# First tiles loaded in order of use, gated outputs bank by bank, keys evicted by ScalarE, attention steps joined

## What was changed

- Start: `x` and the first weight units are loaded in smaller pieces, in alternation; only the gain columns of the parameters are loaded first. The first unit is split in halves; the four first units are used one after the other (units 2 and 3 were interleaved); the squares for the first norm are interleaved with the next splits.
- GLA output: the second bank is waited for just before it is used. The last split of a GLA round is moved ahead on both engines, and the logs of the gates are divided in two steps.
- MLA: the keys `kn` are copied out of PSUM by ScalarE (VectorE before). Scores 2 and 3 come before transposes 0 and 1, and outputs 0 and 1 before transposes 2 and 3. Each head has an `att` bank of its own. The gating and the high parts of the outputs move to the end of the round. One split of the rope keys moves ahead of the normed latents.

```diff
-            load_x(0)
-            sp.dma_start(raw[:, 0, :], stream_in[0, :, 0:UNIT]).then_inc(first_loaded, 16)
-            load_x(1)
-            sp.dma_start(raw[:, 1, :], stream_in[1, :, 0:UNIT]).then_inc(raw_ready[0], 16)
-            load_x(2)
-            load_x(3)
-            sp.dma_start(raw[:, 2:4, :], stream_in[0:2, :, UNIT:2 * UNIT].rearrange("u p n -> p u n"))\
-                .then_inc(raw_ready[1], 16)
+            sp.dma_start(x[:, 0:2, :], x_in[:, 0:2, :]).then_inc(x_begun, 16)
+            sp.dma_start(raw[:, 0, 0:half_unit], stream_in[0, :, 0:half_unit]).then_inc(first_loaded[0], 16)
+            sp.dma_start(x[:, 2:4, :], x_in[:, 2:4, :]).then_inc(x_loaded[0], 16)
+            sp.dma_start(raw[:, 0, half_unit:UNIT], stream_in[0, :, half_unit:UNIT])\
+                .then_inc(first_loaded[1], 16)
+            sp.dma_start(x[:, 4:8, :], x_in[:, 4:8, :]).then_inc(x_loaded[1], 16)
+            sp.dma_start(raw[:, 1, :], stream_in[1, :, 0:UNIT]).then_inc(raw_ready[0], 16)
+            sp.dma_start(x[:, 8:12, :], x_in[:, 8:12, :]).then_inc(x_loaded[2], 16)
+            sp.dma_start(raw[:, 2, :], stream_in[0, :, UNIT:2 * UNIT]).then_inc(third_loaded, 16)
+            sp.dma_start(x[:, 12:16, :], x_in[:, 12:16, :]).then_inc(x_loaded[3], 16)
+            sp.dma_start(raw[:, 3, :], stream_in[1, :, UNIT:2 * UNIT]).then_inc(raw_ready[1], 16)
+            sp.dma_start(par[:, KT:N_PARAMS], params_in[:, KT:N_PARAMS]).then_inc(loaded, 16)
...
-            act.dma_start(par[:, :], params_in).then_inc(loaded, 16)
+            act.dma_start(par[:, 0:KT], params_in[:, 0:KT]).then_inc(gain_loaded, 16)
...
-            first_outputs = [bank(m, "glaout", 0, 0)[:, 0:T] for m in range(2)]
+            first_outputs = [acc[m][:, 0:T] for m in range(2)]
             for heads in (range(G_HEADS - 1), (G_HEADS - 1,)):
                 for m in range(2):
+                    if 0 in heads:
+                        bank(m, "glaout", 0, 0)
...
-                pe.wait_ge(ptr_ready, FREE + 4 * i + max(n - 1, 0))
+                pe.wait_ge(aout_ready, FREE + 4 * i)
                 for t, (at, width) in enumerate(((0, P), (P, T))):
                     tt = slice(t * P, (t + 1) * P)
-                    o = att[n % 2][:, at:at + width]
+                    o = att[n][:, at:at + width]
...
-                transposes(i, 0)
-                transposes(i, 1)
-                feature_tile("mla", i, 10, 0, 3, n_hi, n_lo)
-
-                pe.wait_ge(tok_taken, FREE + 2 * count(3, "mla", i, 1))
-                outputs(i, 0)
-                outputs(i, 1)
                 taken(pe, 1, "mla", i, 1)
                 taken(pe, 0, "mla", i, 2)
                 scores(i, 2)
                 scores(i, 3)
+                transposes(i, 0)
+                transposes(i, 1)
+                feature_tile("mla", i, 10, 0, 3, n_hi, n_lo)
                 feature_tile("mla", i, 12, 1, 3, n_hi, n_lo)
+
+                pe.wait_ge(tok_taken, FREE + 2 * count(3, "mla", i, 1))
+                outputs(i, 0)
+                outputs(i, 1)
                 transposes(i, 2)
                 transposes(i, 3)
...
-                    if j in (2, 4):
+                    if j in (2, 3, 4, 5):
                         n = j // 2 - 1
                         unit_is_done("mla", i, j)
-                        nc.scalar.activation(qn[:, 2 * n:2 * n + 2, :], acc[1][:, :], ACT.Copy)\
-                            .then_inc(acc_taken[1], 1)
+                        b = 1 - j % 2
+                        nc.scalar.activation((kn, qn)[b][:, 2 * n:2 * n + 2, :], acc[b][:, :], ACT.Copy)\
+                            .then_inc(acc_taken[b], 1)
...
-                    if j in (3, 5):
-                        n = j // 2 - 1
-                        unit_is_done("mla", i, j)
-                        nc.vector.tensor_copy(kn[:, 2 * n:2 * n + 2, :], acc[0][:, :])\
-                            .then_inc(acc_taken[0], 1)
...
-                    if j in (6, 12):
-                        first = 2 * (j // 12)
+                    if j in (6, 10):
+                        first = 2 * (j // 10)
```

More of the change, by code:

```diff
@@ L356, in program @@
         x_loaded = [sem(f"x_loaded{g}") for g in range(KT // 4)]
-        first_loaded = sem("first_loaded")
+        gain_loaded = sem("gain_loaded")
+        x_begun = sem("x_begun")
+        first_loaded = [sem(f"first_loaded{n}") for n in range(2)]
+        third_loaded = sem("third_loaded")
+        first_hi_ready = sem("first_hi_ready")
+        first_lo_ready = sem("first_lo_ready")
         msum_added = sem("msum_added")
@@ L573, in _ @@
         def _(sp):
-            def load_x(g):
-                sp.dma_start(x[:, 4 * g:4 * g + 4, :], x_in[:, 4 * g:4 * g + 4, :]).then_inc(x_loaded[g], 16)
-            load_x(0)
-            sp.dma_start(raw[:, 0, :], stream_in[0, :, 0:UNIT]).then_inc(first_loaded, 16)
-            load_x(1)
-            sp.dma_start(raw[:, 1, :], stream_in[1, :, 0:UNIT]).then_inc(raw_ready[0], 16)
-            load_x(2)
-            load_x(3)
-            sp.dma_start(raw[:, 2:4, :], stream_in[0:2, :, UNIT:2 * UNIT].rearrange("u p n -> p u n"))\
-                .then_inc(raw_ready[1], 16)
+            half_unit = UNIT // 2
+            sp.dma_start(x[:, 0:2, :], x_in[:, 0:2, :]).then_inc(x_begun, 16)
[4 more added lines that the diff above has]
+            sp.dma_start(x[:, 4:8, :], x_in[:, 4:8, :]).then_inc(x_loaded[1], 16)
+            sp.dma_start(raw[:, 1, :], stream_in[1, :, 0:UNIT]).then_inc(raw_ready[0], 16)
+            sp.dma_start(x[:, 8:12, :], x_in[:, 8:12, :]).then_inc(x_loaded[2], 16)
[3 more added lines that the diff above has]
+            sp.dma_start(par[:, KT:N_PARAMS], params_in[:, KT:N_PARAMS]).then_inc(loaded, 16)
             sp.wait_ge(lo_ready, 2)
@@ L722, in _, with first_unit @@
             pe.wait_ge(const_ready, 4)
-            def first_half(o, u, half):
-                pe.wait_ge(lo_ready, u + 1)
+            def first_unit(o, u):
+                if u:
+                    pe.wait_ge(lo_ready, u + 1)
                 for c in range(8):
-                    k = 8 * half + c
+                    if u == 0 and c in (0, 4):
+                        pe.wait_ge((first_lo_ready, lo_ready)[c // 4], 1)
+                    k = 8 * (u // 2) + c
                     pe.wait_ge(xlo_ready, k + 1)
@@ L734, in _ @@
             o_query = bank(1, "mix", 0, 0)[:, 0:T]
[L735 to L744, removed]
+            for u in range(4):
+                first_unit((o_gates, o_query)[u % 2], u)
             def mix_sum(n):
@@ L1077, in transposes @@
                 for b in range(3):
-                    last = nc.tensor.transpose(att[n % 2][:, b * P:(b + 1) * P],
+                    last = nc.tensor.transpose(att[n][:, b * P:(b + 1) * P],
                                                probs[:, n % 2, b * P:(b + 1) * P], ident[:, :])
@@ L1082, in outputs @@
             def outputs(i, n):
-                pe.wait_ge(aout_ready, FREE + 4 * i + 2 * (n // 2))
                 pe.wait_ge(ptr_ready, FREE + 4 * i + n + 1)
-                o = att[2 + n % 2][:, 0:T]
+                o = att[n][:, 0:T]
                 vv = slice(n * A_V, (n + 1) * A_V)
@@ L1186, in _ @@
             nc.scalar.activation(ones_r[:, :], ones[:, :], ACT.Copy)
-            act.wait_ge(loaded, 16)
+            act.wait_ge(gain_loaded, 16)
             def first_high(k):
-                if k % 4 == 0:
+                if k == 0:
+                    act.wait_ge(x_begun, 16)
+                elif k == 2 or k > 2 and k % 4 == 0:
                     act.wait_ge(x_loaded[k // 4], 16)
@@ L1197, in first_squares, with first_half_high @@
                                      ACT.Square).then_inc(squares_ready, 1)
+            def first_half_high(n):
+                act.wait_ge(first_loaded[n], 16)
+                cols = slice(n * UNIT // 2, (n + 1) * UNIT // 2)
+                return nc.scalar.activation(w_hi[:, 0, cols], raw[:, 0, cols], ACT.Copy)
             for k in range(KT):
[L1200 to L1203, removed]
+                first_high(k)
+                if k == 1:
+                    first_half_high(0).then_inc(first_hi_ready, 1)
+                if k == 3:
+                    first_half_high(1).then_inc(hi_ready, 1)
+                if k == 7:
                     act.wait_ge(raw_ready[0], 16)
                     nc.scalar.activation(w_hi[:, 1, :], raw[:, 1, :], ACT.Copy).then_inc(hi_ready, 1)
[L1206 to L1209, removed]
+                if k == 11:
+                    act.wait_ge(third_loaded, 16)
+                    nc.scalar.activation(w_hi[:, 2, :], raw[:, 2, :], ACT.Copy).then_inc(hi_ready, 1)
+            act.wait_ge(raw_ready[1], 16)
+            nc.scalar.activation(w_hi[:, 3, :], raw[:, 3, :], ACT.Copy).then_inc(hi_ready, 1)
+            first_squares(0)
+            first_squares(1)
             split("gates", None, 0)
             split("gates", None, 1)
-            for g in range(KT // 4):
```

(108 more changed lines are left out.)

## The computation

```python
h = rmsnorm(x, norm_mix_g); proj = h @ w_in + b_in        # gates i, f; q, k, v, o, ...
...
y = (rms_norm(o_gla) * silu(gate)).reshape(T, 2048) @ l0_gla_w_out   # 4 heads of 512
...
q = (rms_norm(c_q) @ w_qb)   # 16 heads of 128 + 64
k, v = split(rms_norm(c_kv) @ w_kvb)
s = q @ k.T * scale; s = where(causal, s, min); p = softmax(s)
y = ((p @ v) * silu(gate)) @ l1_mla_w_out
```

## Baseline

| what | value |
|---|---|
| median of three | 2128.89 us |
| profiled execution | 2127.94 us, span 2126.2 us |
| PE busy | 2094.5 us (99%), 17518 matmuls |
| VectorE busy | 1339.0 us (63%) |
| ScalarE busy | 1144.0 us (54%) |
| DMA | 393.94 MB, mean 185 GB/s |

### One profiled run, no edit

How to read it: one execution, slowest core, us unless ns; L and a number is a source line. 1 busy time by engine, 2 the same in 40 slices (tenths; PEclk the granted TensorE clock), 3 DMA queues, 4 the chain that set the end, 5 groups by cost and what they waited for, 6 DMA issues and landing times.

```text
span 2126.2 us, 46194 instructions
## 1 busy us (share of the span) xinstructions
PE 2094.5 (99%) x17518; PEld 2054.4 (97%) x17518; DVE 1339.0 (63%) x1772; ACT 1144.0 (54%) x1554; POOL 235.0 (11%) x280
## 2 busy tenths in 40 slices
PE   7999999999999999999999999999999999999998
PEld 7999999999999999999999999999999989899997
DVE  7765665555557777777775555566565558766634
ACT  6554454444456555565654454655555455566643
POOL 0000000100110111111111010111101111111110
PEclk9999999999999999999999999999999999999999
DMA  6454545555555555555555655545445454444443
GB/s 236 160 195 176 182 173 198 182 199 196 179 196 199 196 197 188 190 195 197 192 187 206 224 199 223 182 174 193 175 162 194 161 178 168 170 158 165 171 171 125
DMA packets 55863, 393.94 MB, mean 185 GB/s; under 512 B 6129, under 2 KB 6257, under 8 KB 9218
## 3 DMA queue, kind: packets, MB, share of 16 engines
q1 hardware_dynamic: 55648, 392.85, 51.5%
q10 hardware_dynamic: 162, 0.36, 0.0%
HBM read 391.09 MB, written 2.10 MB: 185 GB/s over the span
## 4 chain that ended last, share of the span: by engine, by line
PE 85%; issue 11%; DVE 2%; POOL 1%; DMA 1%; ACT 0%; SPq 0%; POOLq 0%; DVEq 0%; ACTq 0%
PE acc L651 24%; PE acc L653 24%; PE acc L652 24%; PE tok L700 2%; PE tok L698 2%; PE tok L699 2%; DMA raw<-stream_in 1%; DVE w_lo L1652 1%; POOL sumsq_g L2422 1%; PE att L1070 1%; PE att L1071 0%; PE att L651 0%; PE att L652 0%; PE att L653 0%; PE att L944 0%
## 5 line engine op out<-in xcount | busy, mean ns | idle before, releaser
L1652 DVE TENSOR_TENSOR w_lo<-raw,w_hi 128x1024 fp32r<-128x1024 f32 x735 | 895.8, 1233 | 632.3 <-ACT w_hi L1164 628.6
L1164 ACT ACTIVATE w_hi<-raw 128x1024 fp32r<-128x1024 f32 x733 | 759.4, 1056 | 583.6 <-PE acc L653 345.1
L651 PE MATMUL acc<-n_hi,w_hi 128*128 128x256 f32 x3360 | 936.7, 279 | 5.5 <-DVE n_lo L2220 5.5
L652 PE MATMUL acc<-n_lo,w_hi 128*128 128x256 f32 x3360 | 931.8, 277 | 0.0
L653 PE MATMUL acc<-n_hi,w_lo 128*128 128x256 f32 x3360 | 931.8, 277 | 0.0
L651 PEld LDWEIGHTS acc<-n_hi,w_hi 128*128 128x128 f32 x3360 | 634.0, 189 | 7.6 <-issue 6.7
L652 PEld LDWEIGHTS acc<-n_lo,w_hi 128*128 128x128 f32 x3360 | 634.0, 189 | 0.4
L653 PEld LDWEIGHTS acc<-n_hi,w_lo 128*128 128x128 f32 x3360 | 633.3, 188 | 0.0
L651 PE MATMUL acc<-f_hi,w_hi 128*128 128x256 f32 x688 | 189.9, 276 | 0.0
L652 PE MATMUL acc<-f_lo,w_hi 128*128 128x256 f32 x688 | 189.9, 276 | 0.0
L653 PE MATMUL acc<-f_hi,w_lo 128*128 128x256 f32 x688 | 189.9, 276 | 0.0
(11 more groups left out here) (392 smaller groups left out, 3101.4 us busy)
## 6 DMA issues: line engine op xcount, KB each, us to landing
raw<-stream_in SPq DMA_DIRECT2D x369, 1024.0 KB, 4.8
x<-x_in SPq DMA_DIRECT2D x4, 512.0 KB, 7.9
out<-x SPq DMA_DIRECT2D x3, 512.0 KB, 2.6
raw<-stream_in SPq DMA_DIRECT2D x2, 512.0 KB, 7.0
v_bias<-v_bias_in SPq DMA_DIRECT2D x1, 512.0 KB, 6.3
out<-x SPq DMA_DIRECT2D x2, 256.0 KB, 2.2
par<-params_in ACTq DMA_DIRECT2D x1, 287.0 KB, 5.0
pos_i<-positions_in SPq DMA_DIRECT2D x1, 128.0 KB, 6.2
```

The costliest lines, as they stand in the source:

```text
L651: nc.tensor.matmul(out, w_hi[:, s, wc], hi[:, k, :], start=first, stop=False)
L652: nc.tensor.matmul(out, w_hi[:, s, wc], lo[:, k, :], start=False, stop=False)
L1164: nc.scalar.activation(w_hi[:, s, :], raw[:, s, :], ACT.Copy).then_inc(hi_ready, 1)
L1652: nc.vector.tensor_tensor(w_lo[:, s, :], raw[:, s, :], w_hi[:, s, :].bitcast(fp32), ALU.subtract).then_inc(lo_ready, 1)
```

## Expected

The matrix engine (PE), busy 99% of the span, was taken to bound the kernel. Terms 3.5 + 5.6 + 3.3 = 12.4 us off 2128.9 us gave 2116.5 us, range 2111 to 2122.5.

## Measured

Run time stayed within half a per cent, down by 0.22%.

The median of 15 runs is 2124.45 us against 2127.61 us before on the same chips. Some executions take about 40 us more, seven of the 15 after and four of the 15 before, and the ratios in this document leave them out. The ratio of the others is 0.9978, 95% interval 0.9969 to 0.9988, so the kernel is about 4.7 us faster, not 12.4.

A forecast was written before the change was run, and what follows sets the result against it.

The forecast's parts named there:

- The start: First weight units: first matmul near 6.3 us instead of PE standing 9.7 us; PE gains 3.5 us.
- The GLA output: Gated outputs: asking only for the first bank removes PE's 3.9 us wait and regains 51 missing matmuls, 5.6 us.
- The keys: MLA key copy: ScalarE frees the bank sooner, removing PE's 1.8 us wait and half pace behind it, 3.3 us.
- The joined attention steps: MLA attention rounds: PE shows no wait in the later rounds, so 0 us.
- The rival named in the prediction: MLA attention: scores wait for the previous round's outputs, PE stalls some 4 us in four rounds, 2133 us; slower 0.04.

## Review

### Why the prediction was wrong

The change made the kernel 4.7 us faster (ratio 0.9978), while 12.4 us were predicted. The main cause of the gain is the GLA output, where PE now asks for the first PSUM bank alone: the GLA part of the change by itself gives 4.5 us (ratio 0.9979, 0.9966 to 0.9992). The main cause of the shortfall is the start: 3.5 us were to come from it, and it costs time instead. With the start put back and all else as changed, the kernel took 2119.56 us (ratio 0.9965, 0.9952 to 0.9978). PE's first matmul with the merge stage's output, a place that only the start can move, comes at 566.4 to 567.1 us in three profiles with the old start and at 568.5 to 570.0 us in three with the new one.

PE's program, cut at the same matmuls in the two profiles of the kernel before and after (us):

| stretch | before | after | difference |
|---|---|---|---|
| start to the merge output (`mg_hi`) | 567.1 | 568.5 | +1.4 |
| to the first GLA scores (`q_e`) | 847.7 | 848.5 | +0.8 |
| to the GLA output (`og_hi`) | 241.7 | 237.3 | -4.4 |
| to the latents of MLA (`l_square`) | 149.6 | 149.7 | +0.1 |
| to the first token tile of MLA (`c_hi` in `tok`) | 26.7 | 25.0 | -1.7 |
| to the MLA output (`mo_hi`) | 187.2 | 189.7 | +2.5 |
| to the end | 106.2 | 102.8 | -3.4 |

The third line is the gain; all seven profiles of kernels with the GLA part have 237.3 us there. The last line is the pace of the MLA output projection, whose cause is open (below); without it this pair would differ by 1.3 us.

**The start: the failed step.** The prediction took PE's earlier first matmul for time saved at the end. The first matmul came at 7.65 us instead of 9.68 (6.3 predicted: ScalarE waited 1.20 us for the half unit of weights), and at 28 us PE led by 2.2 us, in a second profile of the same kernel by 0.8 us. But the next thing PE needs is not weights: at 53 us it needs rows made from the first gates, by a chain of small steps that alternates between ScalarE and VectorE. The rows came no earlier than before (52.9 us against 52.5), though VectorE had the first norm 2.2 us earlier, since the change also put the logs of the gates ahead of a weight split on ScalarE. VectorE then stood 3.33 us for that split, with the sums of the logs behind it in its program. PE waited 1.8 us, and some 2 us after the wait its matmuls came every 213 ns for about 3 us, which is 256 columns at 1.2 GHz (granted clock 0.83 over that stretch of 10 us): the lead was gone and a loss stood in its place, 1.4 us where the output of the merge begins in one profile and 2.2 us in the second. With the logs put behind the splits again PE did not wait there, and the output of the merge began 4.7 us earlier than in the whole change, 3.3 us earlier than in the kernel before. This is shown, in one profile; that the total falls by as much is not (2123.63 us, ratio 0.9975, 0.9956 to 0.9993).

The Trainium skill, page "ScalarE: Activation LUTs", section "Table sets: the hidden batching unit", names one set of tables that has both exp and ln. This trace has a table load of 1.28 us before each of the two, both on the chain of the gates; whether one load would do here was not tried.

**The GLA output: right, with its size a little off.** 5.6 us were predicted from the matmuls missing around the wait. The wait of 3.9 us is gone, the stretch holds 90 matmuls instead of 40, and the GLA part alone gives 4.5 us. Before, PE waited until VectorE had copied the last tile out of the second bank; with this part it starts 3.6 us before that copy. The rest hangs on the pace of the output projection, which the prediction did not know of: 90.0 us with the GLA part alone, and 90.0 us in one execution and 86.8 us in another of the whole change, against 89.6 us before with the half pace at its front.

**The keys: the term was mis-sized.** 3.3 us were predicted, from PE's wait of 1.8 us for VectorE's copy and the half pace behind it. With the keys alone copied by VectorE again, the stretch from the latents to the first token tile grows from 25.0 to 25.7 us. VectorE was busy almost without a break there, and PE now waits for its weight splits (1.1 us) and rotated queries (1.0 us) instead: the named releaser was only the last of a row of VectorE's jobs, and one copy of 0.69 us was taken out of that row. The half pace that lies in the 26.7 us of the kernel before is no fixed part of the wait: the stretch took 25.1 us with the MLA part put back, where the wait was again 1.8 us and the granted clock stayed at 1.00.

**The joined attention steps: no wait was predicted to matter, and there is one.** Scores 2 and 3 now come two units earlier and meet queries that VectorE has not yet rotated (1.55 us in the first round). From the first token tile of MLA to its output it is 189.7 us after and 187.2 us before.

Still, putting the MLA part back raised the ratio, from 0.9978 to 0.9996 with the new start and from 0.9965 to 0.9979 with the old one: 3.8 and 3.0 us, with intervals that overlap. The profiles do not put this into the attention steps. With the new start it lies in the MLA output projection, 86.8 us after and 90.2 us with the MLA part put back. With the old start that projection took 90.2 us in both kernels, and the difference lies in the GLA output (86.8 against 90.0 us), which comes ahead of all that the MLA part changes. So a gain from the MLA part is not shown. The MLA output was 87 us long in three profiles of kernels with the new start and all of the MLA part, and 90 us in the profiles of the kernel before and of four others; why is open.

The rival named in the prediction, a stall of 4 us in each of four rounds, did not come: from its token tiles to those of the next round the first round takes 52.9 us, the second 51.3 us and the third 50.6 us, against 51.0 us each before.

### What to carry to other kernels

An earlier start is worth what is left of it at the next wait: follow the lead to the next place where another chain meets the busy engine, and see whether that chain moves too. An engine named as the releaser of a wait may be busy all along; then taking one job from it is worth about that job (0.7 us here), not the wait. When two engines take turns in a chain, moving one step ahead on the one can park the other behind what it displaced.

### What the runs showed of the hardware

Outside the stretches at half clock, a steady stretch of 128x256 matmuls, each with a weight load of its own, goes at one of two paces, about 113.4 ns or 117.7 ns from start to start (86.8 and 90.0 us over 765 steps of the GLA output), both at a granted clock of 1.00, and mostly keeps it: in the slower GLA output of the changed kernel the first 36 steps came at the faster pace and 730 at the slower. The same program showed both at the GLA output in two executions. In one execution, with the keys copied by VectorE, the slower pace held from about 320 to 1370 us; at 4.3 ns a matmul and some 8,900 matmuls that is an estimated 38 us of its 2166.06 us. What chooses the pace was not found. The Trainium skill, page "TensorE: Matmul & The Clock Gate", section "Wait — 56ns, not 53.3ns?", gives for back-to-back matmuls N / 2.4 GHz and about 2.5 ns more, an estimate of 109.2 ns for 256 columns; both paces measured here are longer, and they decide.

One wait does not settle the clock. Behind a wait of 1.8 us for the keys the granted clock of the 10 us around it was 0.83 in two profiles (the kernel before and the GLA part alone), and behind one of 1.7 or 1.8 us it was 1.00 in two others (the keys copied by VectorE again, and the MLA part put back).
